# Single transposes between products in the expert loop of a mixture-of-experts step

## What was changed

Each transpose is put alone between two 512-column products inside a chunk: after the third and the fourth pair of products with the high half, and after the first and the third product with the low half. The waits of a batch stand before its first transpose. The gathered transposes go from behind (g,1,3) and (d,0,2) into (d,0,0) and (d,0,3); the hidden ones from behind (g,b,1) and (g,b,2) into those chunks. The operations of ScalarE and VectorE that read the gathered transposes move one chunk later in their program order; those that read the hidden ones stay.

```diff
@@ ScalarE, body
-                    if part == 1 and not last:
+                    if part == 2 and not last:
                         gathered_half(e + 1, 1 - pr2, 0)
-                if not last and (kind, b, part) == ("u", 1, 0):
+                if not last and (kind, b, part) == ("u", 1, 1):
                     gathered_half(e + 1, 1 - pr2, 1)
@@ TensorE
-        def products(n, e, banks, x, first, final):
+        def products(n, e, banks, x, first, final, between):
...
-            for j, q, at in steps:
+            for i, (j, q, at) in enumerate(steps):
                 dst = psum[banks + q][0:SLOTS, :]
                 mm(dst, x[j][1], wh[:, j, at], start=(first and j == 0), stop=False)
                 mm(dst, x[j][0], wh[:, j, at], start=False, stop=False)
+                if i >= 2:
+                    between(i - 2)
             chunk_ready(pe, n, e)
-            for j, q, at in steps:
+            for i, (j, q, at) in enumerate(steps):
                 last = mm(psum[banks + q][0:SLOTS, :], x[j][0], wl[:, j, at], start=False, stop=(final and j == 1))
+                if i in (0, 2):
+                    between(2 + i // 2)
             last.then_inc(w_used, 1)
...
+        def gathered_T_step(e, pr2, hf, k):
+            if k == 0:
+                if hf == 0:
+                    pe.wait_ge(xg_in[pr2], 8 * e + (8 if pr2 else 16))
+                pe.wait_ge(xs_f, 2 * e + hf)
+            at = slice((4 * hf + k) * P, (4 * hf + k + 1) * P)
+            last = tr(psum[7][:, k * SLOTS:(k + 1) * SLOTS], xg[0:SLOTS, pr2, at], ident[0:SLOTS, 0:SLOTS])
+            if k == 3:
+                last.then_inc(ga_ps, 1)
+
+        def hid_T_step(e, half, j):
+            if j == 0:
+                pe.wait_ge(hid_rd, 4 * e + (half + 1))
+                if half % 2:
+                    pe.wait_ge(ht_lo, 4 * e + half)
+            hb = hid[0:SLOTS, half % 2, :].rearrange("s (p j) -> s j p", j=4)
+            last = tr(psum[6][:, j * SLOTS:(j + 1) * SLOTS], hb[:, j, :], ident[0:SLOTS, 0:SLOTS])
+            if j == 3:
+                last.then_inc(ht_ps, 1)
@@ TensorE, body
-                    down(n, e, b, part)
+                    if not last and b == 0 and part in (0, 3):
+                        down(n, e, b, part, lambda i: gathered_T_step(e + 1, 1 - pr2, part // 3, i))
+                    else:
+                        down(n, e, b, part)
+                elif kind == "g" and part in (1, 2):
+                    up_or_gate(n, e, kind, part, xs[1 - pr2 if nxt else pr2],
+                               lambda i: hid_T_step(e, 2 * (1 - b) + part - 1, i))
                 else:
                     up_or_gate(n, e, kind, part, xs[1 - pr2 if nxt else pr2])
-                if kind == "g" and part in (1, 2):
-                    half = 2 * (1 - b) + part - 1
-                    if part == 2:
-                        pe.wait_ge(ht_lo, 4 * e + half)
-                    hid_T(e, half)
...
-                if not last and (kind, b, part) == ("g", 1, 3):
-                    pe.wait_ge(xs_f, 2 * e + 2)
-                    pe.wait_ge(xg_in[1 - pr2], 8 * e + (24 if pr2 else 16))
-                    gathered_T(1 - pr2, 0)
-                if not last and (kind, b, part) == ("d", 0, 2):
-                    pe.wait_ge(xs_f, 2 * e + 3)
-                    gathered_T(1 - pr2, 1)
@@ VectorE, body
-                if not last and (kind, b, part) == ("d", 0, 0):
+                if not last and (kind, b, part) == ("d", 0, 1):
                     gathered(e + 1, 0)
-                if not last and (kind, b, part) == ("d", 0, 2):
+                if not last and (kind, b, part) == ("d", 0, 3):
                     gathered_lo(e + 1, 1 - pr2, 0)
-                if not last and (kind, b, part) == ("d", 0, 3):
+                if not last and (kind, b, part) == ("u", 1, 0):
                     gathered(e + 1, 1)
-                if not last and (kind, b, part) == ("u", 1, 1):
+                if not last and (kind, b, part) == ("u", 1, 2):
                     gathered_lo(e + 1, 1 - pr2, 1)
```

More of the change, by code:

```diff
@@ L966, in products, with up_or_gate, down @@
                 mm(dst, x[j][0], wh[:, j, at], start=False, stop=False)
+                if i >= 2:
+                    between(i - 2)
             chunk_ready(pe, n, e)
-            for j, q, at in steps:
+            for i, (j, q, at) in enumerate(steps):
                 last = mm(psum[banks + q][0:SLOTS, :], x[j][0], wl[:, j, at], start=False, stop=(final and j == 1))
+                if i in (0, 2):
+                    between(2 + i // 2)
             last.then_inc(w_used, 1)
-        def up_or_gate(n, e, kind, part, x):
+        def up_or_gate(n, e, kind, part, x, between=lambda i: None):
             products(n, e, 0 if kind == "g" else 2, [[a[:, 2 * part + j, :] for a in x] for j in range(2)],
-                     part == 0, part == 3)
-        def down(n, e, b, part):
+                     part == 0, part == 3, between)
+        def down(n, e, b, part, between=lambda i: None):
             at = [slice((2 * (part % 2) + j) * SLOTS, (2 * (part % 2) + j + 1) * SLOTS) for j in range(2)]
             products(n, e, 4, [[a[:, at[j]] for a in hidT[part // 2]] for j in range(2)],
-                     b == 0 and part == 0, b == 1 and part == 3)
+                     b == 0 and part == 0, b == 1 and part == 3, between)
+        def gathered_T_step(e, pr2, hf, k):
[16 more added lines that the diff above has]
+                last.then_inc(ht_ps, 1)
         def hid_T(e, b):
```

## The computation

```python
def _expert_choice_ffn(h, router_w, wg, wu, wd):
    bsz, n, _ = h.shape
    cap = EC_CAPACITY_FACTOR * n // N_EXPERTS
    probs = jax.nn.softmax((h @ router_w).astype(jnp.float32), axis=-1)
    gate, idx = lax.top_k(jnp.swapaxes(probs, 1, 2), cap)
    b_idx = jnp.arange(bsz)[:, None, None]
    xs = h[b_idx, idx]
    hid = jax.nn.silu(jnp.einsum('becd,edf->becf', xs, wg)) * jnp.einsum('becd,edf->becf', xs, wu)
    ye = jnp.einsum('becf,efd->becd', hid, wd) * gate[..., None].astype(h.dtype)
    return jnp.zeros_like(h).at[b_idx, idx].add(ye)
```

## The kernel as it stood

| | |
|---|---|
| time, median of 3 runs | 1654.58 us (1652.83 to 1656.48) |
| the profiled execution: time, span | 1652.98 us, 1651.2 us |
| TensorE busy over the span | 1516.5 us (92%) |
| TensorE busy from 600 to 1500 us | 100.00 of each 100 us, granted clock 1.00 |
| VectorE busy, ScalarE busy over the span | 1282.8 us (78%), 1008.4 us (61%) |
| VectorE, ScalarE busy, 1000 to 1100 us | 88.58 us, 74.85 us |
| mean of one split: ScalarE's cast, VectorE's subtraction | 1.912 us, 2.290 us |
| chain that ended last | PE 83%, DVE 8%, ACT 3%, DMA 3% |
| 16 DMA engines, 1000 to 1100 us | 1.00 busy, 373 GB/s |

### Profiler output for the unedited kernel

How to read it: one execution, slowest core, us unless ns; L and a number is a source line. 1 busy time by engine, 2 the same in 40 slices (tenths; PEclk the granted TensorE clock), 3 DMA queues, 4 the chain that set the end, 5 groups by cost and what they waited for, 6 DMA issues and landing times.

```text
span 1651.2 us, 19540 instructions
## 1 busy us (share of the span) xinstructions
PE 1516.5 (92%) x7022; PEld 1052.7 (64%) x7022; DVE 1282.8 (78%) x1127; ACT 1008.4 (61%) x807; POOL 194.0 (12%) x110
## 2 busy tenths in 40 slices
PE   5799898879948999999999999999999999999991
PEld 2698776547745666666666666666666666666650
DVE  5647736784557988989889898898988989889873
ACT  6313444242325777777777777777777777777752
POOL 0301210000000020220202202022020220201200
PEclk9899899999858999999999999999999999999995
DMA  9421123357138999999999999999999999999943
GB/s 354 125 77 52 51 77 97 100 199 296 41 101 307 364 371 379 390 359 381 376 375 376 364 384 372 373 387 359 385 373 367 386 366 382 369 375 369 367 186 135
DMA packets 127667, 476.71 MB, mean 289 GB/s; under 512 B 11406, under 2 KB 21898, under 8 KB 111244
## 3 DMA queue, kind: packets, MB, share of 16 engines
q1 hardware_dynamic: 116304, 447.77, 72.7%
q0 software_dynamic: 3728, 13.11, 3.1%
q10 hardware_dynamic: 7596, 15.30, 2.6%
HBM read 462.51 MB, written 13.64 MB: 288 GB/s over the span
## 4 chain that ended last, share of the span: by engine, by line
PE 83%; DVE 8%; ACT 3%; DMA 3%; issue 2%; POOL 0%; SPq 0%; ACTq 0%; POOLq 0%; DVEq 0%
PE banks L965 22%; PE banks L969 22%; PE banks L966 22%; PE banks L329 3%; PE banks L330 3%; PE banks L331 3%; PE banks L986 2%; DVE w_lo L295 1%; ACT w_hi L291 1%; DMA raw<-in_ada_w 1%; PE banks L919 1%; PE banks L758 1%; PE banks L836 1%; PE banks L955 1%; DVE arena L1184 1%
## 5 line engine op out<-in xcount | busy, mean ns | idle before, releaser
L295 DVE TENSOR_TENSOR w_lo<-raw,w_hi 128x2048 fp32r<-128x2048 f32 x232 | 531.1, 2290 | 174.0 <-ACT w_hi L291 169.7
L291 ACT CAST w_hi<-raw 128x2048 fp32r<-128x2048 f32 x232 | 443.1, 1912 | 134.7 <-PE banks L969 66.5
L965 PE MATMUL banks<-w_hi,act_lo 128*80 128x512 f32 x1152 | 457.5, 397 | 1.7 <-DVE act_lo L1414 1.7
L966 PE MATMUL banks<-w_hi,act_hi 128*80 128x512 f32 x1152 | 454.9, 395 | 0.0
L969 PE MATMUL banks<-w_lo,act_hi 128*80 128x512 f32 x1152 | 314.6, 395 | 0.0
L295 DVE TENSOR_TENSOR w_lo<-arena,w_hi 128x2048 fp32r<-128x2048 f32 x96 | 220.0, 2291 | 37.7 <-ACT w_hi L291 37.7
L965 PEld LDWEIGHTS banks<-w_hi,act_lo 128*80 128x80 f32 x1152 | 173.2, 150 | 95.6 <-issue 2.6
L969 PEld LDWEIGHTS banks<-w_lo,act_hi 128*80 128x80 f32 x1152 | 171.0, 148 | 96.7 <-issue 1.4
L966 PEld LDWEIGHTS banks<-w_hi,act_hi 128*80 128x80 f32 x1152 | 171.7, 149 | 92.4 <-issue 1.6
L291 ACT CAST w_hi<-arena 128x2048 fp32r<-128x2048 f32 x96 | 183.6, 1913 | 62.4 <-PE banks L969 62.4
L295 DVE TENSOR_TENSOR act_lo<-raw,act_hi 128x2048 fp32r<-128x2048 f32 x64 | 146.7, 2292 | 17.3 <-ACT act_hi L291 17.3
(11 more groups left out here) (225 smaller groups left out, 1764.7 us busy)
## 6 DMA issues: line engine op xcount, KB each, us to landing
raw<-in_exp_down SPq DMA_DIRECT2D x126, 1024.0 KB, 7.0
raw<-in_exp_gate SPq DMA_DIRECT2D x66, 1024.0 KB, 7.6
arena<-in_exp_up SPq DMA_DIRECT2D x64, 1024.0 KB, 7.6
raw<-in_exp_up SPq DMA_DIRECT2D x64, 1024.0 KB, 8.0
arena<-in_exp_gate SPq DMA_DIRECT2D x62, 1024.0 KB, 7.4
raw<-in_ada_w SPq DMA_DIRECT2D x24, 1024.0 KB, 5.6
raw<-in_w_in SPq DMA_DIRECT2D x12, 1024.0 KB, 5.2
arena<-in_x_lat ACTq DMA_DIRECT2D x8, 512.0 KB, 10.4
```

Of the source, the lines that this page charges most:

```text
L291: nc.scalar.copy(w_chunk(w_hi, n), raw_chunk(n)).then_inc(hi_done, 1)
L295: nc.vector.tensor_tensor(w_chunk(w_lo, n), raw_chunk(n), w_chunk(w_hi, n), ALU.subtract).then_inc(lo_done, 1)
L965: mm(dst, x[j][1], wh[:, j, at], start=(first and j == 0), stop=False)
L966: mm(dst, x[j][0], wh[:, j, at], start=False, stop=False)
```

## A guess before measuring

The prediction took TensorE to bound the expert loop; spreading the transposes counted as zero and three kinds of stall as 4.2 us an expert, so fifteen experts add 63 us to 1654.6: 1718 us, 8 in 10 between 1700 and 1734.

## Measured

New time over old: 1.0534, so slower.

The changed kernel takes 1743.6 us (median of 4 runs, 1742.8 to 1743.9) where the kernel before takes 1655.37 us: 5.3% slower, ratio 1.0534 with a 95% interval from 1.0516 to 1.0553. The profiled execution's span is 1741.6 us (1651.2 before).

What follows compares the result with a forecast made beforehand.

Steps and rivals of the forecast that it cites:

- TensorE bounds the expert loop: Expert loop: TensorE's matmuls follow one another without a gap, 2.77 us a chunk, 0.23 us a product.
- each wait was priced at its own length: TensorE's stalls in the expert loop: each counted only as its idle time, 4.2 us an expert in all.
- the gathered transposes wait 1.3 us for VectorE's add: Second half's gathered transposes: the add goes one chunk later, they only 6 products (1.39 us), so TensorE stalls 1.3 us.
- the next expert's first gate product waits 2.2 us for its low half: First chunk reading the next expert's low half: subtraction a chunk later, plus ScalarE's cast waiting a little; stall 2.2 us.
- the first transpose of a second hidden batch waits 0.35 us, twice: Second hidden batch: its first lone transpose waits for the first batch's low half, 0.35 us, twice an expert.
- 24 lone transposes cost as much as six batches: TensorE, per expert: batches cost some 2.3 us, lone transposes 1.7 to 2.9; worth -0.6 to +0.6, taken as zero.
- no stall is won back: TensorE's chain: each stall also delays the release of weight buffers, so all 4.2 us an expert stay lost.
- The strongest way to the other side: VectorE's moved operations come early enough, a lone transpose costs 0.07 us: 1645 us; faster by over 0.2% given 0.03.

## Afterwards

### Why the prediction was wrong

The forecast was 1718 us in a range from 1700 to 1734; the kernel took 1743.6. The direction and most of the mechanism held: TensorE bounds the expert loop, and VectorE's and ScalarE's moved operations come too late for it. The step that failed is that each wait was priced at its own length. The longest wait also brought TensorE's granted clock down, which cost another 20 us.

The main cause of the slowdown is that the operations that read the gathered transposes were placed one chunk later than TensorE could bear. With those six lines put back, and every transpose left alone between products, the kernel took 1669.35 us in place of 1743.6: 74 of the 88 us. The one subtraction that makes the low half of the next expert's rows carries 49 of them when put back alone (1694.7 us), and moved alone in the kernel before it costs 46 us (1699.8 us). The other 14 us are the wait of the second hidden batch for the low half of the first, twice an expert, less what the lone transposes save: with the six lines put back and a second PSUM bank, so that this wait goes too, the kernel took 1645.95 us. That kernel, in which nothing waits, is the measure for the waits below.

Point by point, for one expert:

- That the gathered transposes wait 1.3 us for VectorE's add: their chunk takes 4.49 us where it takes 3.05 in the kernel in which nothing waits, 1.44 more. Right.
- That the next expert's first gate product waits 2.2 us for its low half: it began 2.36 us late. Right.
- That the first transpose of a second hidden batch waits 0.35 us, twice: the two chunks grew by 0.66 and 0.61 us. How late VectorE is was read rightly (it ended at 1023.65 where TensorE was ready at 1023.27), but the sum ended at VectorE's last cycle. The transpose began 0.15 us after that, and the next product stood 0.11 us behind it, not 0.03 as behind a transpose that didn't wait. All four waits came to 5.1 us, not 4.2, which is 14 us over 15 experts, most of it here. This term was mis-sized.
- That 24 lone transposes cost as much as six batches: they save 0.55 us an expert. A pass of the kernel in which nothing waits takes 68.32 us, one of the kernel before 68.87. The estimate of 0.07 to 0.12 us each held the measured 0.077, near its lower end; the middle was taken. That is 8 us in the other direction.
- That a wait costs its own length: this is the step that failed. The sum priced each wait by TensorE's idle time alone. After the wait of 2.36 us the granted clock fell from 1.00 to about half (1.2 GHz), and the chunk behind it took up to 4.41 us instead of 2.83, in 13 of 15 experts: 20 us in all. With the one subtraction put back this wait goes, and the clock stayed at 1.00 throughout the loop.

Together: 63 + 14 - 8 + 20 = 89 us, and the loop grew by 88.4. Without the fall of the clock the same terms give 1724 us, inside the range, so this one step decides it. That the mis-sized wait and the saved transposes partly cancel in such a sum is luck.

The forecast also held that no stall is won back, since each delays the release of the weight buffers too. That was right only in part. When the longest wait was taken away alone, one of the shorter ones grew from 0.36 to 0.74 us, because VectorE had used the long one to catch up: 0.37 of its 2.36 us had been won back.

The strongest way to the other side was that no stall would arise, at 1645 us. The kernel with no stall took 1645.95 us, but it needed the old places of the consumers and a second PSUM bank for that.

### What to carry to other kernels

When an engine with no idle time is given its work in finer pieces, take the wait ahead of each piece and ask when its releaser ends. Here the gathered transposes moved by about half a chunk and the operations behind them by a whole one; six such lines cost 74 us, while the finer pieces themselves won 8. Read such a margin from the two timelines, releaser's end against the start of what needs it, and add the hand-over (0.06 to 0.15 us here) before calling it met. And price a recurring idle time of TensorE by what follows it too: here two microseconds of idle could cost another 1.57.

### What the runs showed of the hardware

The granted clock fell after some idle times of TensorE and not after all that were alike. The idle times of 1.23 to 1.29 us before the gathered transposes of (d,0,3) brought it down in none of 15 passes. Those of 2.04 us that recur every 71 us did in 6 of 15 (the passes took 72.71 us instead of 71.14), and those of 2.18 to 2.22 us that recur every 75 us in 13 of 15. So length alone doesn't decide it. The fall came at most 1.4 us after the first product behind the wait, often in the middle of a chunk; in one pass it came 0.03 us before that product, and otherwise the records show 1.00 for the whole idle time. The clock was back within about a microsecond of the start of the next chunk, before or after it. The Trainium skill, page "TensorE: Matmul & The Clock Gate", section "HAM oscillation — how this bites in real kernels", tells of a kernel whose clock falls to half after a wait in each turn of its loop; the 0.52 in this trace agrees with that. The waits that the section tells of last some 3 to 5 us; here 2.04 us were enough in six passes. What decides between two waits of the same 2.04 us of idle, one with a fall and one without, no run here shows.

What a transpose adds depends on what stands around it. Four hidden transposes in a row took 0.39 us until the next product, 0.098 each; four gathered ones whose rows are read without a stride took 0.23 (1019.66 to 1019.89 in the kernel before), 0.058 each. Their shapes are the same; the strided loads last 0.21 us in the records, the plain ones 0.15. Alone between products both kinds add 0.07 to 0.08 us. The load of such a lone hidden transpose (0.20 us from 1019.96 in the changed kernel) ends before the transpose starts at 1020.19, under the product before it, which is probably why the stride no longer counts. The same page of the Trainium skill, section "LDWEIGHTS (loading the stationary operand)", gives a load time by the number of columns alone; for the 128 columns here its formula makes an estimate of 0.107 us. The strided transposes in a row stand nearly that far apart, the plain ones only 0.058, so the columns alone don't decide it here.
